# GpSimd's weight subtraction in four instructions of 512 columns: a two-layer hybrid decoder trunk on one core

## The edit

Each subtraction on POOL, until now one instruction over 2048 columns, becomes four instructions over 512 columns each, one after the other. The wait for `hi_ready` stands once ahead of the four, and only the last one increments `lo_ready`. DVE's subtractions are unchanged.

```diff
             def low_unit(s, m):
                 pool.wait_ge(hi_ready[s].sem, m + 1)
-                pool.tensor_tensor(w_lo[s][:], raw[s][:], w_hi[s][:].bitcast(F32), ALU.subtract)\
-                    .then_inc(lo_ready[s].sem, 1)
+                for q in range(4):
+                    cols = slice(q * UNIT // 4, (q + 1) * UNIT // 4)
+                    last = pool.tensor_tensor(w_lo[s][:, cols], raw[s][:, cols], w_hi[s][:, cols].bitcast(F32),
+                                              ALU.subtract)
+                last.then_inc(lo_ready[s].sem, 1)
```

## The computation

```python
x = x + 0.5 * swiglu(rmsnorm(x, f1n), f1w13, f1w2)            # d_ff 2816
z, xbc, dt, q, k, v, g_ssd, g_attn = split_cols(rmsnorm(x, mn) @ w_in, IN_SIZES)
y = ssd_scan(silu(conv4(xbc)), softplus(dt + dt_bias), -exp(a_log), state)
y = grouped_rmsnorm((y + d_skip * xs) * silu(z), ssd_norm, 8)
o = merge_by_lse([dilated_attn(q, k, v, bias, dil, window) for dil, window in heads])
x = x + (sigmoid(g_ssd) * (y @ w_ssd_out) + sigmoid(g_attn) * (o @ w_attn_out)) @ w_o
x = x + 0.5 * swiglu(rmsnorm(x, f2n), f2w13, f2w2)
```

## The kernel as it stood

| | us |
|---|---|
| median of 3 runs (2476.75 to 2480.17) | 2478.96 |
| span of the profiled execution | 2479.5 |
| busy: PE, DVE, ACT, POOL | 2237.7, 1291.6, 985.0, 417.0 |
| the 77 subtractions on POOL | 358.0 |
| the 172 subtractions on DVE | 394.3 |

### Its profile

The page is one execution under the profiler, slowest core; times in us unless marked ns, Lnnn a source line. Parts: engine busy times, 40 slices in busy tenths (PEclk is TensorE's granted clock), DMA queues, the critical chain, the costliest instruction groups (busy, mean ns, idle before and its releaser), DMA issues.

```text
span 2479.5 us, 38482 instructions
## 1 busy us (share of the span) xinstructions
PE 2237.7 (90%) x15036; PEld 2079.1 (84%) x15036; DVE 1291.6 (52%) x1936; ACT 985.0 (40%) x1121; POOL 417.0 (17%) x162
## 2 busy tenths in 40 slices
PE   7999899988898888899989989999798889869996
PEld 5999889976677788799889989898677778869996
DVE  3553546665656472454355453576665663544543
ACT  3552434253333432454255434343432334325532
POOL 2000002211222355200000000121122223640000
PEclk9999989789888889999999999897988889989998
DMA  7444543413433333344444437442233332434441
GB/s 200 160 165 139 177 149 123 132 52 103 123 92 105 96 103 126 124 158 152 155 129 159 160 120 206 137 132 84 84 99 98 105 115 71 150 107 141 162 157 65
DMA packets 258231, 317.05 MB, mean 128 GB/s; under 512 B 9070, under 2 KB 232846, under 8 KB 258010
## 3 DMA queue, kind: packets, MB, share of 16 engines
q1 hardware_dynamic: 249656, 287.92, 36.4%
q0 software_dynamic: 7776, 26.73, 3.6%
q10 hardware_dynamic: 680, 0.80, 0.1%
HBM read 291.44 MB, written 26.33 MB: 128 GB/s over the span
## 4 chain that ended last, share of the span: by engine, by line
PE 72%; DVE 11%; PEld 5%; ACT 4%; issue 3%; POOL 3%; DVEq 1%; DMA 1%; SPq 0%; PEldq 0%; ACTq 0%; POOLq 0%
PE ps L1415 18%; PE ps L1417 17%; PE ps L1416 17%; PE ps L1516 4%; POOL w_lo L1336 3%; PE ps L1836 2%; PE ps L1832 2%; ACT w_hi L672 2%; DVE a_tri L1207 2%; DVE w_lo L923 1%; PE ps L1779 1%; PEld ps L1415 1%; PEld ps L1691 1%; PE ps L1500 1%; PEld ps L1417 1%
## 5 line engine op out<-in xcount | busy, mean ns | idle before, releaser
L1415 PE MATMUL ps<-u_hi,w_hi 128*128 128x288 f32 x2736 | 866.5, 317 | 50.0 <-DVE u_lo L950 39.7
L1416 PE MATMUL ps<-u_lo,w_hi 128*128 128x288 f32 x2736 | 848.3, 310 | 0.0
L1417 PE MATMUL ps<-u_hi,w_lo 128*128 128x288 f32 x2736 | 845.1, 309 | 0.0
L672 ACT ACTIVATE w_hi<-w_raw 128x2048 fp32r<-128x2048 f32 x249 | 476.2, 1912 | 660.7 <-PE ps L1417 634.8
L923 DVE TENSOR_TENSOR w_lo<-w_raw,w_hi 128x2048 fp32r<-128x2048 f32 x172 | 394.3, 2292 | 547.2 <-ACT w_hi L672 547.1
L1415 PEld LDWEIGHTS ps<-u_hi,w_hi 128*128 128x128 f32 x2736 | 554.7, 203 | 57.3 <-issue 53.7
L1416 PEld LDWEIGHTS ps<-u_lo,w_hi 128*128 128x128 f32 x2736 | 555.8, 203 | 0.5
L1417 PEld LDWEIGHTS ps<-u_hi,w_lo 128*128 128x128 f32 x2736 | 554.8, 203 | 0.0
L1336 POOL TENSOR_TENSOR w_lo<-w_raw,w_hi 128x2048 fp32r<-128x2048 f32 x77 | 358.0, 4649 | 626.0 <-ACT w_hi L672 625.8
L1415 PE MATMUL ps<-h_hi,w_hi 128*128 (+1 forms) x704 | 209.2, 297 | 14.6 <-DVE w_lo L923 14.6
L1417 PE MATMUL ps<-h_hi,w_lo 128*128 (+1 forms) x704 | 207.9, 295 | 0.0
(11 more groups left out here) (270 smaller groups left out, 2803.6 us busy)
## 6 DMA issues: line engine op xcount, KB each, us to landing
w_raw<-in_ffn_w_dram SPq DMA_DIRECT2D x128, 1024.0 KB, 5.0
w_raw<-in_w_in_dram SPq DMA_DIRECT2D x82, 1024.0 KB, 5.3
h<-in_state_ssm_dram SPq DMA_DIRECT2D x32, 512.0 KB, 4.1
out_dram<-h POOLq DMA_DIRECT2D x32, 512.0 KB, 3.8
w_raw<-in_w_ssd_out_dram SPq DMA_DIRECT2D x16, 1024.0 KB, 4.9
kv_in<-in_cache_kv_w_dram SPq DMA_DIRECT2D x32, 256.0 KB, 4.1
w_raw<-in_w_o_dram SPq DMA_DIRECT2D x8, 1024.0 KB, 5.0
w_raw<-in_ffn_w_dram SPq DMA_DIRECT2D x8, 512.0 KB, 3.5
```

The lines of the kernel that those rows point to most:

```text
L672: act.activation(w_hi[s][:], raw[s][:], ACT.Copy).then_inc(hi_ready[s].sem, 1)
L1415: pe.matmul(out, wh, hi, start=first, stop=False)
L1416: pe.matmul(out, wh, lo, start=False, stop=False)
L1417: return pe.matmul(out, wl, hi, start=False, stop=last)
```

## A guess before measuring

PE was taken as the bound, busy 90% of the span. Per layer, 2.3 us lost on DVE bursts, 1.2 gained at the merge and 3.2 lost in the output stage gave 4.3; two layers 8.6, so 2488 us, range 2466 to 2505.

## Measured

About level: a run takes 0.45% more time than it did.

The changed kernel takes 2491.25 us (median of 5 runs, 2489.67 to 2493.76) beside 2478.96 us for the kernel before: a ratio of 1.0045 as estimated over all the runs, 95% interval 1.0033 to 1.0058. By the two medians it is slower by 12.3 us (0.50%). The forecast was 2488, slower, so sign and range hold. Whether the reasons hold is another matter: the waits that the number was added up from came out at half of their size, and the rest of the loss stands in no step of the sum.

A forecast was written before the change was run, and what follows sets the result against it.

The forecast's parts named there:

- near 3.2: SSD stage, `b_diag` burst: PE's wait ahead of L1799 (L1802 after the change) should stay near 3.2 us.
- d: Every split unit on POOL: growth from three added instruction costs, taken as 0.23 us, bounds 0 and 1.08.
- f = 0.08 per instruction: POOL subtractions: fixed cost in us per instruction, derived from subtractions of 128 and 2048 columns; d = 3f.
- 32 terms of d: Whole forecast sum: the 8.6 us contains d 32 times; with d = 0 it comes to +1.2 us.
- One for one: POOL's piece boundaries: pieces and DVE instructions alternate, one DVE instruction per gap; chance 0.42, 8.6 us slower.
- the rival of two per gap: POOL's gaps: DVE gets two instructions in per gap, so 7.5 us faster, 2472 us; chance 0.18.
- POOL keeps the port: Between POOL's pieces: DVE finds no gap, so 7.8 us slower, 2487 us; chance 0.20.
- 10 of the 11 pieces in a layer lose d = 0.23: 2.3 us: Chain pieces where DVE's burst outlasts the four POOL pieces: 10 of 11 end later, 2.3 us lost a layer.
- The merge: Merge, three DVE instructions ahead of PE: alternation ends the last one 1.2 us earlier per layer.
- The output stage: Output stage, where PE waits for POOL: DVE let in between pieces and longer units lose 3.2 us a layer.
- the unit of the scaled products: Output stage: three of four scaled products go between the pieces, making that unit 1.4 us later.
- the 10 that was named: Output stage: PE's wait for POOL should grow from 6.8 us to about 10 a layer.

The follow-up runs named there:

- the drain: The changed kernel with a drain of POOL ahead of the four pieces that follow the sample-state DMAs; ratio 0.9916 to the kernel before.
- the 2000-column split: Each POOL subtraction of the kernel before made one instruction of 2000 columns and three of 16; ratio 0.9990 to the kernel before.
- the eight units alone: Kernel before with four pieces only in the 8 of 77 units behind a sample-state DMA issue: 1.0018; undone there, four pieces in the other 69: 0.9994.
- one that took 25 us of waits away: Kernel before, whole subtractions, with even head groups' subtraction moved ahead of the second sample-state DMA; 2433.55 us, ratio 0.9810.

## Afterwards

### Why the prediction was right, and where it was not

**The sign and the place of the waits.** That four pieces give PE nothing where DVE's burst is longer than the pieces held at the `b_diag` bursts: 3.10 us at L1802 where "near 3.2" was forecast, and several moderate DVE instructions instead of one long one.

**d.** The term "I take 0.23" was mis-sized: 0.40 us by the unit of 4.93. The step from f = 0.08 per instruction, out of subtractions of 128 columns, was too small; three instructions cost 0.13 each. With 0.40 the same sum, with its 32 terms of d, is 14 us instead of 8.6.

**One for one.** Right nearly everywhere POOL comes to the unit from a wait for ACT. One unit of layer 0, at 642.69 us, let `xdte_s`, `flat` and `b_diag` pass in one gap and took 3.25 us for its last piece, as the rival of two per gap would have it. Wrong in the four units a layer right behind a DMA issue, where no gap opens: there the rival "POOL keeps the port" holds. The Trainium skill (GPSIMD Engine Reference, Instruction dispatch) says that consecutive Pool instructions do not wait for each other's cores. Behind the DMA issue the trace agrees with what the rival made of it: no DVE instruction got in during 4.93 us. At the other units DVE was let in, so the rule alone does not say when a gap opens. That cores out of step are the reason is supported by the `a_tri` held ahead of the subtraction's row, and was not shown: the drain that was to test it moved the subtraction away.

**"10 of the 11 pieces in a layer lose d = 0.23: 2.3 us".** Ahead of the output stage PE's idle time changed by -0.5 us in layer 0 (-3.8 in the x/B/C stage, +3.3 in SSD) and by -0.1 in layer 1. The x/B/C stage of layer 0 gained in this execution where a small loss was forecast (with the same code there, the kernel with pieces ahead of the output stage only has -0.9), and PE's longer waits for `a_tri` (31.1 us instead of 27.2) were taken back at other waits. The term came out at about nothing, which offset the d that was too small.

**The merge.** Forecast 1.2 us earlier; the wait fell from 8.8 to 7.4, by 1.4. Right.

**The output stage.** Forecast a loss of 3.2 besides the merge, so 2.0 net; PE's idle time grew by 2.4 and 2.5. Right as a wait. PE's waits for POOL rose from 6.8 to 7.9 only, less than the 10 that was named, because the longest of them (3.4) has given way to one of 2.9 for L1305 and one of 1.1 for POOL. One step in it came out otherwise: beside the unit of the scaled products only one of them went in between, not three (5.22 us instead of 4.59), because POOL began that unit 2.8 us ahead of the first product instead of 0.9.

**What the sum left out.** It put the time of the kernel equal to its waits. The waits came to +4.3 us, half of the forecast 8.6, and PE's busy time, by the clock, to +7.5, which no step had. That 2488 lies so near 2491 is therefore partly luck. The trace of before had the sign of it: the matmul of L1779 behind the 4.39 us took 1.16 us, and the same line's shortest takes 0.59.

**What stays open.** Two things are shown: the clock falls behind PE's waits for `a_tri`, and filling them brings it back. Why the change lowered the clock is not: those waits were there before, and most of them grew by 0.40 us only. Why two pieces or the 2000-column split raised it in these runs, why the eight units alone account for less than half of the loss (by the ratios, within wide intervals) though undoing them removes all of it, and how much of the clock's spread between runs of one kernel is chance, the runs do not settle either.

### What to carry to other kernels

Read PE's granted clock stage by stage beside its idle time: here a change that added 4 us of waits lost 12, and one that took 25 us of waits away gained 47. Compare the mean clock of many runs, since one stage of one execution can differ by 4 us with no change in its code. Cutting the instruction that blocks another engine helped here only where the blocked engine's burst was done before the last piece (the merge; `b_diag` with eight pieces), and only where a gap opened at all; moving the whole instruction to where nobody urgent stands behind it gave 1.9%. When a stall is found, first ask what releases the instruction that causes it, and whether it could have started earlier: here it stood behind a DMA that it did not need.

### What the runs showed of the hardware

- Behind an idle time of 6.23 us PE ran at 1.2 GHz for at least 4.2 us; the same four matmuls took 3.78 us there and 1.98 us when the wait had been filled. Behind idle times of 4.3 to 4.8 us the granted clock of the next 4.2 us was 0.50 to 0.64.
- A drain of POOL behind a DMA issue held the next instruction for 4.18 us.
- A subtraction of 2048 columns took 4.53 us in one instruction, 4.93 in four of 512 columns, 4.98 as one of 2000 and three of 16, and 5.52 in eight of 256.
- Behind POOL's DMA issue DVE was not let in between POOL's instructions: the longest `a_tri` was 5.81 us with four pieces and 5.03 with eight, and 1.35 with no DMA issue right ahead. That the drain's 4.18 us and these times are alike suggests that part of POOL is still occupied by the issue for some 4 us behind its row; that is only argued. The issue alone does not hold DVE for so long: with the drain, `a_tri` ran through in 1.82 us.
